# Cached key tiles spread over the tile passes, modulation chunks multiplied in order of landing, and other load orders at the start and before the experts

**Trace summary.** How to read it: one execution, slowest core, us unless ns; L and a number is a source line. 1 busy time by engine, 2 the same in 40 slices (tenths; PEclk the granted TensorE clock), 3 DMA queues, 4 the chain that set the end, 5 groups by cost and what they waited for, 6 DMA issues and landing times.

```text
span 1131.8 us, 14435 instructions
## 1 busy us (share of the span) xinstructions
PE 1057.5 (93%) x4921; PEld 700.6 (62%) x4921; DVE 637.6 (56%) x1280; ACT 272.7 (24%) x609; POOL 306.7 (27%) x350
## 2 busy tenths in 40 slices
PE   3689999999989899999999999799999999999994
PEld 0334555555557556666676775677777777777772
DVE  1445555555566555675766678346656454544443
ACT  1243222222332222332423212121111111111110
POOL 1222222222221101110100000124544545444544
PEclk9889999999967899999999999699999999999998
DMA  9893333333344223422312128748989999898950
GB/s 309 312 364 130 139 137 136 142 143 124 132 112 128 54 77 143 155 94 84 140 58 84 75 90 320 308 145 339 359 302 334 354 342 367 331 351 332 357 200 18
DMA packets 78102, 229.80 MB, mean 203 GB/s; under 512 B 29835, under 2 KB 33566, under 8 KB 62294
## 3 DMA queue, kind: packets, MB, share of 16 engines
q1 hardware_dynamic: 50608, 198.86, 47.2%
q0 software_dynamic: 24048, 26.81, 7.0%
q10 hardware_dynamic: 3382, 3.32, 0.9%
HBM read 201.23 MB, written 88.25 MB: 256 GB/s over the span
## 4 chain that ended last, share of the span: by engine, by line
PE 82%; DVE 8%; DMA 3%; issue 2%; ACT 2%; POOL 1%; ACTq 1%; SPq 0%; DVEq 0%; POOLq 0%
PE bank L1026 14%; PE bank L1385 10%; PE bank L1387 10%; PE bank L1402 10%; PE bank L979 10%; PE bank L1194 9%; PE bank L1139 6%; PE bank L1164 5%; PE bank L1111 2%; PE bank L1007 2%; PE bank L1037 1%; PE bank L991 1%; DMA grope<-in_g_knorm 1%; DMA ada_w<-in_w_ada 1%; PE bank L1216 1%
## 5 line engine op out<-in xcount | busy, mean ns | idle before, releaser
L1026 PE MATMUL bank<-W_in,hT 128*128 128x512 f32 (+3 forms) x480 | 172.1, 539 | 4.7 <-DMA W_in<-in_w_in 4.7
L825 POOL TENSOR_SCALAR st<-st 128x1 f32<-128x1 f32 (+5 forms) x76 | 17.6, 232 | 560.5 <-DVEq L1760 263.4
L1026 PEld LDWEIGHTS bank<-W_in,hT 128*128 128x128 f32 (+1 forms) x480 | 80.6, 185 | 88.4 <-issue 82.6
L1385 PE MATMUL bank<-WG,xT 128*128 128x256 f32 x528 | 121.4, 384 | 1.0 <-DVE xT L2392 1.0
L1402 PE MATMUL bank<-WD,hidT 128*128 128x512 f32 x264 | 119.0, 593 | 1.7 <-DVE hidT L2408 1.7
L1387 PE MATMUL bank<-WU,xT 128*128 128x256 f32 x528 | 119.3, 379 | 0.0
L1194 PE MATMUL bank<-W_out,mT 128*128 128x512 f32 (+1 forms) x288 | 114.4, 560 | 0.1
L1387 PEld LDWEIGHTS bank<-WU,xT 128*128 128x128 f32 x528 | 100.3, 190 | 13.6
L1385 PEld LDWEIGHTS bank<-WG,xT 128*128 128x128 f32 x528 | 99.1, 193 | 13.8 <-issue 1.4
L1164 PEld LDWEIGHTS bank<-vall,probT 128*128 128x128 f32 (+1 forms) x656 | 78.8, 189 | 18.5 <-issue 17.2
L1139 PE MATMUL bank<-kT,qT 104*128 104x512 f32 (+4 forms) x224 | 89.1, 513 | 0.7 <-ACTq L1640 0.6
(11 more groups left out here) (330 smaller groups left out, 1479.6 us busy)
## 6 DMA issues: line engine op xcount, KB each, us to landing
WG<-in_w_gate_e SPq DMA_DIRECT2D x33, 1024.0 KB
WU<-in_w_up_e SPq DMA_DIRECT2D x33, 1024.0 KB
WD<-in_w_down_e SPq DMA_DIRECT2D x33, 1024.0 KB
ada_w<-in_w_ada SPq DMA_DIRECT2D x24, 1024.0 KB, 7.7
residual_scratch<-x_att SPq DMA_DIRECT2D x32, 512.0 KB, 4.5
kbuf<-k_scratch SPq DMA_DIRECT2D x12, 384.0 KB, 5.1
xbuf<-in_x_prompt SPq DMA_DIRECT2D x8, 512.0 KB, 3.7
W_in<-in_w_in SPq DMA_DIRECT2D x2, 2048.0 KB, 22.2
```

What stands on the lines that cost most here:

```text
L1026: ins = mm(out, hT[:, place_of[t] % 2, k, :R], W_in[:, k, c0 + c.start:c0 + c.stop], start=(k == 0), stop=(k == KD - 1))
L1385: mm(psum[2][:, 0:DE], xT[:, k, :], WG[u][:, k, :], start=(k == 0), stop=(k == KD - 1))
```

**Starting point.**

| What | Value |
|---|---|
| Median of 3 runs | 1129.65 us (1127.09 to 1132.47) |
| Profiled execution: time, span | 1133.61 us, 1131.8 us |
| PE busy, DVE busy | 1057.5 us (93%), 637.6 us (56%) |
| PE busy in 0 to 20, 20 to 40, 40 to 60, 60 to 80 us | 5.99, 13.82, 11.95, 15.73 us |
| DMA share in the same stretches | 0.88, 0.77, 1.03, 1.02 |
| PE busy in 200 to 300 us | 100.00 us |
| PE busy in 700 to 900 us | 190.72 us |
| DMA share in 700 to 706, 706 to 712, 720 to 726 us | 0.43, 0.45, 1.01 |

**Task.**

```python
mod = silu(c) @ w_ada + b_ada                        # 1024 x 6144
h = rms_norm(x, g_norm_mix) * (1 + sc_a) + sh_a
proj = h @ w_in                                      # q_lat 256, ckv 128, krope 32, g_u 512, g_v 512
q = per_head_rms_and_rope(rms_norm(q_lat) @ w_uq)    # 8 heads of 96
k, v = keys_values(concat(past_ckv, ckv) @ w_ukv)    # per head 64 + 64
att = chunk_causal_attend(q, k, v)
gm = gelu(g_u) * (w_spatial @ layer_norm(gelu(g_v)) + b_spatial)
x = x + gt_a * (concat(rms_norm(att), rms_norm(gm)) @ w_out)
# top-1 group of 4, top-2 of its 8 experts: 32 SwiGLU experts, 1024 -> 256 -> 1024
x = x + gt_m * sum(weight * expert(rms_norm(x) * (1 + sc_m) + sh_m))
```

**Change tried.** Only one of the four cached key tiles is built before the passes, after the modulation columns; the other three are built in passes 1, 2 and 3, behind the key tile that belongs to the pass, and SP stores all of them. The rotary gains are waited for at chunk 5 in place of chunk 2. The spatial weights are transposed in the sample's pass after its query projection; they and the norm tables are issued after the sample's modulated rows. The query projection stands ahead of the two modulation chunks of its pass. Ahead of the experts, gate and up weights of slot 2 are issued before the last tiles' stores, and its down weights and slot 3 after the first gather of rows has landed.

```diff
     def kvs(i):
-        return ([9 + NC_ - 1] if i == 0 else [seq[i - 1]])
-    early_keys = list(range(9, 9 + NC_ - 1))
+        return ([seq[i - 1]] if i else []) + ([9 + i] if 1 <= i < NC_ else [])
+    early_keys = [9]
...
-    order1 = [("vec", 1), ("grope", 1), ("cT", 1)]
+    order1 = [("vec", 1), ("grope", 1), ("cT", 1), (("xT0", seq[0]), 1), (("xT1", seq[0]), 1), (("adaT", 0), 1)]
     for kt in early_keys:
         order1 += kv_use(kt)
-    order1 += [("wsp0", 1), ("wsp1", 1), (("xT0", seq[0]), 1), (("xT1", seq[0]), 1), (("adaT", 0), 1)]
...
         order1 += [(("gv", t), 2 if t == SAMPLE else 1), (("q0", t), 2), (("q1", t), 2)]
+        if i == 0:
+            order1 += [("wsp0", 1), ("wsp1", 1)]
...
+        for kt in early_keys:
+            store_kv(sp, kt)
         for i, t in enumerate(seq):
...
         sp.wait_ge(s_heads, LAST + 1)
         for b in range(2):
-            load_expert(b % NG * EG + b // NG, b)
+            load_gate_up(b % NG * EG + b // NG, b)
+            load_down(b % NG * EG + b // NG, b)
+        load_gate_up(2 % NG * EG + 2 // NG, 2)
         store_tail(sp, LAST - 1)
         store_tail(sp, LAST)
         sp.wait_ge(s_y, 2 * (LAST + 1))
-        for b in range(2, SLOTS):
-            load_expert(b % NG * EG + b // NG, b)
+        sp.wait_ge(s_xg[0], 16)
+        load_down(2 % NG * EG + 2 // NG, 2)
+        for b in range(3, SLOTS):
+            load_gate_up(b % NG * EG + b // NG, b)
+            load_down(b % NG * EG + b // NG, b)
...
-            if j == 2:
+            if j == 5:
                 pe.wait_ge(s_grope, 16 * 7)
...
-            if j == 3:
-                pe.wait_ge(s_cT, 1)
-                pe.wait_ge(s_fold1, 2)
-                for kt in early_keys:
-                    kv(kt)
-            if j == 5:
-                pe.wait_ge(s_wspl, 16)
-                for half in range(2):
-                    ps = b1.claim(pe, f"wsp{half}")
...
             if j == 6:
                 xT_(0)
         adaT(0)
+        pe.wait_ge(s_cT, 1)
+        pe.wait_ge(s_fold1, 2)
+        for kt in early_keys:
+            kv(kt)
...
             proj(t, "gv", LAT + GW, GW)
+            pe.wait_ge(s_latT, i + 1)
+            if i == 0:
+                pe.wait_ge(s_fold1, 3)
+            n = H * QK // 2
+            ps = [b1.claim(pe, (f"q{half}", t)) for half in range(2)]
+            for k, half in [(0, 0), (0, 1), (1, 0), (1, 1)] if t == SAMPLE else [(0, 0), (1, 0), (0, 1), (1, 1)]:
+                ins = mm(half_rows(ps[half], t, half)[:, 0:n], latT[:, k, :R], W_uq[:, k, half * n:(half + 1) * n], start=(k == 0), stop=(k == 1))
+                if k == 1:
+                    b1.full(ins, (f"q{half}", t))
+            if i == 0:
+                pe.wait_ge(s_wspl, 16)
+                for half in range(2):
+                    ps = b1.claim(pe, f"wsp{half}")
...
             if i < LAST:
                 for j in loop_ada(i):
                     ada(j)
-            pe.wait_ge(s_latT, i + 1)
-            if i == 0:
-                pe.wait_ge(s_fold1, 3)
-            for half in range(2):
-                ps = b1.claim(pe, (f"q{half}", t))
...
         x_squares(0)
-        act.dma_start(wsp[:], w["w_spatial"][0].rearrange("h t s -> t h s")).then_inc(s_wspl, 16)
+        ada(0)
+        hT_half(0)
         act.dma_start(ln_g[:], bcast(w["g_ln_v"], [P, GW])).then_inc(s_params, 16)
         act.dma_start(ln_b[:], bcast(w["b_ln_v"], [P, GW])).then_inc(s_params, 16)
-        for kt in early_keys[:-1]:
+        act.dma_start(wsp[:], w["w_spatial"][0].rearrange("h t s -> t h s")).then_inc(s_wspl, 16)
+        for kt in early_keys:
             kv(kt)
-            store_kv(act, kt)
-        ada(0)
-        hT_half(0)
-        kv(early_keys[-1])
-        store_kv(act, early_keys[-1])
...
-        for kt in early_keys[:-1]:
-            kv(kt)
         ada(0)
...
         hT_half(0)
-        for half in range(2):
-            ps = b1.read(dve, f"wsp{half}")
...
-        kv(early_keys[-1])
+        for kt in early_keys:
+            kv(kt)
+        def spatial_weights():
+            for half in range(2):
+                ps = b1.read(dve, f"wsp{half}")
+                last_read(V.tensor_copy(wspT[:, 4 * half:4 * half + 4, :], ps[:].rearrange("p (h n) -> p h n", n=P)), f"wsp{half}")
+            do(V.memset(wspT[DEC:P, :, 0:DEC], 0.0))
+            signal(s_wsp)
...
             signal(s_qh)
+            if i == 0:
+                spatial_weights()
```

More of the change, by code:

```diff
@@ L320, in build_in @@
         WD.append(sb(f"WD{i}", [P, 2, D]))
+    assert slot_base[2] + 4 * 2 * KD * DE <= W_out_base
     assert slot_base[3] + SLOT_BYTES <= keep_out and slot_base[1] + SLOT_BYTES <= qbuf_base
@@ L759, in _, with load_gate_up, load_down @@
             sp.dma_start(x_att[:R, s % 2], x_rows[t]).then_inc(s_ld2["x"][s % 2], 16)
-        def load_expert(e, u):
+        def load_gate_up(e, u):
             sp.dma_start(WG[u][:], w["w_gate_e"][0, e].rearrange("(p k) n -> p k n", k=KD)).then_inc(s_wd[u], 16)
             sp.dma_start(WU[u][:], w["w_up_e"][0, e].rearrange("(p k) n -> p k n", k=KD)).then_inc(s_wd[u], 16)
+        def load_down(e, u):
             sp.dma_start(WD[u][:], w["w_down_e"][0, e].rearrange("(p k) n -> p k n", k=2)).then_inc(s_wd[u], 16)
@@ L1056, in _ @@
                 b1.full(ins, "cT")
-            if j == 3:
-                pe.wait_ge(s_cT, 1)
-                pe.wait_ge(s_fold1, 2)
-                for kt in early_keys:
-                    kv(kt)
-            if j == 5:
-                pe.wait_ge(s_wspl, 16)
-                for half in range(2):
-                    ps = b1.claim(pe, f"wsp{half}")
-                    for i in range(4):
-                        ins = tr(ps[:, i * P:(i + 1) * P], wsp[:, 4 * half + i, :], P)
-                    b1.full(ins, f"wsp{half}")
             if j == 6:
@@ L1100, in _ @@
             proj(t, "gv", LAT + GW, GW)
+            pe.wait_ge(s_latT, i + 1)
[11 more added lines that the diff above has]
+                    ps = b1.claim(pe, f"wsp{half}")
+                    for j in range(4):
+                        ins = tr(ps[:, j * P:(j + 1) * P], wsp[:, 4 * half + j, :], P)
+                    b1.full(ins, f"wsp{half}")
             if i < LAST:
@@ L1882, in _ @@
         hT_half(0)
-        for half in range(2):
-            ps = b1.read(dve, f"wsp{half}")
-            last_read(V.tensor_copy(wspT[:, 4 * half:4 * half + 4, :], ps[:].rearrange("p (h n) -> p h n", n=P)), f"wsp{half}")
-        do(V.memset(wspT[DEC:P, :, 0:DEC], 0.0))
-        signal(s_wsp)
-        kv(early_keys[-1])
+        for kt in early_keys:
[6 more added lines that the diff above has]
+            signal(s_wsp)
         def late_constants():
```

**Effect.** The kernel now needs 0.74% more time.

The changed kernel took 1137.92 us (median of 4 runs, 1137.71 to 1141.85) against 1128.37 us for the kernel before in the same comparison; the ratio is 1.0074 with a 95% interval of 1.0046 to 1.0102. (The ratio is not the quotient of the two medians, which is 1.0085.) It is slower, where 1122.5 us had been forecast. Its profiled execution took 1141.85 us, with a span of 1140.1 us.

What follows compares the result with a forecast made beforehand. The prediction took the start as bound by transfers the kernel holds back, the passes by TensorE, the step into the experts by one gather. It summed -15 + 13 - 5 = -7 us to 1122.5 us, range 1112 to 1134 us.

Steps and rivals of the forecast that it cites:

- the price of the passes: Prompt passes 1 to 3: three moved key tiles cost 5.7 us of TensorE and 7.5 us of waiting, 13 us given back.
- the start: Before the prompt passes: chunks multiplied as they land, with key stores, spatial weights and norm tables kept out, gain 15 us.
- the experts: Step into the experts: the first gather shortens when 4 MB of expert weights are issued only after it, 5 us less.
- The waits for a bank: Passes 1 to 3, ahead of the value projection: TensorE waits 2.5 us per pass for the second key tile's bank, 7.5 us.
- the sum: Whole kernel: -15 us before the passes, +13 us in them, -5 us at the expert step, making -7 us.
- moved matmuls: Passes 1 to 3: three cached key tiles cost TensorE 1.88 us each, 5.7 us in all.
- the start of the sample's latent projection at 36 us: Before the passes: with chunk 7 landing near 30 us, this projection starts near 36 us, where it had started at 49.58 us.
- the 60 us forecast: Next tile's latent projection, 75.82 us before, starts near 60 us, as chunks 8 and 9 still come through full queues.
- The reason given for the gain: Before the passes: late chunk reloads bound it; chunk order and fewer key stores, weights and tables there save 15 us.
- The gather: Step into the experts: the first gather, 9.33 us beside 6 MB of expert weights, takes 4.3 us, weights still in time.
- The bad case: Whole kernel: 1137 us if bank waits are 6 us per pass, early gain only 6 us, gather unchanged; slower had chance 0.16.

**Why the prediction was wrong.**

The step that failed is the price of the passes: they were to give back 13 us of the 20 us that the start and the experts were to gain, and they cost 23.1 us. The waits for a bank were put too low and the slow clock behind each wait was not in the sum at all. The start then gained less than forecast. In the traced pair, the forecast of -7 us became +8.3 us: 10 us more in the passes, 4 us less gained at the start, 2.5 us more gained at the experts, and 3.8 us in a stretch that the change does not touch.

The main cause of the measured outcome, 1137.92 us against 1128.37, is the move of three cached key tiles into the first three prompt passes. Those passes went from 85.7 to 108.8 us, 23.1 us more, and took back the 11.1 us that the start gained and the 7.5 us that the step into the experts gained. With that move alone the kernel before went to 1145.88 us, 16.6 us over its median of 1129.24 us in the same comparison, and the same three passes took 108.7 us.

**Passes: the mechanism was right, its price was not.** The prediction said that the seven-bank rotation gives the value projection the bank of the second key tile's first half, and that TensorE would wait there 2.5 us a pass; with 5.7 us of moved matmuls that made 13 us. The bank wait was there, and longer: 4.26 us in pass 1, 3.06 and 3.07 us in passes 2 and 3. Another 1.40 us came earlier in pass 1, ahead of transposes that take the bank of the pass's own key tile: 11.8 us in place of 7.5. The 2.5 us did not follow from the prediction's own figures: a second tile emptied 5.5 us after 121.1 us, and TensorE there 2 us after 121.37 us, make 3.2 us, and passes 2 and 3 waited 3.06 and 3.07. Pass 1 was worse for two reasons. TensorE had about 1 us less to do ahead of the bank, as the sample's key tile takes 1.08 us and a prompt tile's 1.88 us. And VectorE came to the second key tile later: 23.3 us after the pass's start (88.03 - 64.72), against 21.7 us in pass 2 (123.89 - 102.23). The moved matmuls cost 5.3 us, as they overlap a little. Together 17 us.

**Passes: one term was missing, the clock.** Behind each wait for the value projection's bank the granted clock stood at one half for some time, and the value projections took 9.38, 8.52 and 9.78 us where they took 7.09: 6.4 us, which with the 17 us makes some 23 us. That a wait brings this without the extra work of the other engines was shown by adding waits alone to the kernel before: after 3.50 and 2.75 us the projection took 8.83 us, after 2.74 us 7.13, after three waits of 0.83 to 0.84 us 7.13 each. What decides between 2.75 and 2.74 us was not shown.

**Two causes share the wait.** When, in the changed kernel, the value projection was sent to a bank that ScalarE alone reads, the waits ahead of it fell from 10.4 to 2.0 us and the kernel took 1131.63 us, 6.3 us less. The passes still took 101.7 us, 16 us more than before: 5.2 us of moved matmuls, 5.3 us of waits and 4.7 us of slow projections. VectorE empties key banks in order, 6.0 us apart, and TensorE now waited for the pass's own key tile, 1.40 and 1.89 us in two of the passes, with the slow clock behind it both times. So the value projection's place in the rotation is part of the waits. That the rest comes from two key tiles in one pass on VectorE and GpSimd is read from the timelines; no run took one of the tiles off these engines.

**Start: 15 us were forecast, 11.1 came.** The step that failed here is the start of the sample's latent projection at 36 us; it came at 45.70. Its transfers were not what held it: a placement written for the old order puts it into bank 6, and by the new order that bank holds the first half of the early key tile, which VectorE emptied at 45.6 us; TensorE waited 5.76 us. With that one placement changed the sample's projection started at 37.13 us, and the next tile's at 62.09 us, near the 60 us forecast, behind the last modulation chunk. The kernel then took 1134.07 us, 3.9 us less by the medians, though its runs spread over 14 us. The reason given for the gain was also incomplete. It named the chunks' order and transfers kept out of the stretch, three key stores among them; with the three key tiles alone moved out, their matmuls and evictions included, and chunks, tables and weights in their old order, the start already gained 10.0 us.

**Experts: the mechanism was right, the size near.** The gather was to fall from 9.33 to 4.3 us, and it took 4.67 us; the weights came in time, as TensorE waited for none of them. From the gather's issue to the second expert block the traces give 7.5 us less and not 5, because the transposes behind the gather and the first block's gate matmuls also ran at a higher clock. In the kernel before, the granted clock was 0.50 from 726 to 732 us and these matmuls took 5.61 us; in the changed kernel it was 1.00 and they took 3.69 us. By itself this part made the kernel before 3.8 us faster by the medians (1.9 to 5.8 us); why not 7.5 stays open.

**A stretch that was not in the sum.** The attention stage, the same work in every kernel, took from 357.27 us at a mean granted clock of 0.98 to 367.71 us at 0.93; in the profiled pair it adds 3.8 us. Two other kernels with the whole change in them took 363.63 and 367.65 us, so this is no cost of the change that the traces show. How much of it is in the unprofiled executions was not seen, so the sum of the other terms, +4.5 us, and the measured 9.6 us are not fully joined.

**The bad case met the number by luck.** The prediction named 1137 us for bank waits of 6 us a pass, a start gain of 6 us and an unchanged gather. By its own terms that adds up to 1129.65 - 6 + 18 + 5.7, or 1147 us, so 1137 was a slip in the sum. Its conditions did not come either: the bank waits were 5.66, 3.06 and 3.07 us, the start gained 11.1 us and the gather shrank.

**What to carry to other kernels.**

Where matmul results rotate through few banks in a fixed list, a result added to the list shifts who waits for whom: for every result, find the one a full rotation earlier, and time its last reader by the engine that empties it in order, before moving work into a loop in which TensorE has no idle time. Price a wait of TensorE by its length and by the slow matmuls behind it. And when an order changes, look again at every placement that was written by hand for the old one.

**What the runs showed of the hardware.**

The granted clock fell after short waits in a stretch that was otherwise busy at full clock. With waits of 3.06 to 4.26 us it fell in all nine such passes: of the changed kernel, of the changed kernel with the first latents in another bank, and of the kernel before with the key tiles alone moved. In the kernel before with waits alone added, 2.75 us lowered it and 2.74 us did not, so the wait's length alone does not decide. In the changed kernel with the value projection in another bank, two short waits near each other, 1.40 and 1.28 us with 1.7 us of small matmuls between, lowered it too. So did one wait of 1.89 us, behind which it fell at about 153.9 us (worked out from the mean of 0.78 from 152.40 to 155.00 us), before the next short wait at 154.7 us. Waits of 0.83 to 0.84 us alone did not. Windows over the pair, then over the single wait (length, TensorE's busy time and count, granted clock, DMA share, GB/s):

```profile
83.00:86.00 3.00, 1.60 (x13) 1.00 0.53 213
86.00:88.30 2.30, 1.05 (x16) 1.00 0.38 84
88.30:91.00 2.70, 2.67 (x4) 0.63 0.26 98
91.00:97.00 6.00, 6.00 (x14) 0.88 0.16 66
...
152.40:155.00 2.60, 2.42 (x18) 0.78 0.55 221
155.00:160.00 5.00, 5.00 (x6) 0.50 0.21 82
```

The price in the value projection was 1.4 to 3.1 us a time. The Trainium skill, page "TensorE: Matmul & The Clock Gate", section "A second HAM failure mode: psum-queue depth-cycling", tells of a kernel that cycles through PSUM banks, where brief idle times between groups of matmuls make the clock go down and up and cost throughput. The traces here agree: the slow clock cost 6.4 us in three passes of the changed kernel.
